# A gated delta stage whose clears, second matrices, gates, solving and low parts are placed anew

## The chip, the cores and the metric

The kernel runs on one core of a Trainium2 chip. The metric is the device time of one launch in microseconds, the median of the runs shown. Six instruction streams work side by side: TensorE (PE; its weight loads are listed as PEld), VectorE (DVE), ScalarE (ACT), GpSimd (POOL) and SyncE (SP), which issues the transfers. They meet at semaphores; on each engine instructions run in the order written.

## The reference

One encoder block for two requests of 256 tokens, width 1024, all in float32. What matters here is the gated delta net (GDN), 8 heads, forward and backward, chunks of 64 in the reference (the kernel takes chunks of 128):

```
a_low = where(strict, einsum('bhnid,bhnjd->bhnij', kb, k) * gam, 0)
t_inv = triangular_solve(a_low + eye, eye, lower=True, unit_diagonal=True)
u = t_inv @ vb ;  w = t_inv @ (kb * exp(dec))
v_new = u - w @ s ;  o = q_dec @ s + (q k^T * gam) @ v_new ;  s = s * last + k_dec^T @ v_new
```

Beside it stand a state-space scan (SSD) and gates: 16 tiles of `sigmoid`-gate inputs, each a product of the normed tokens (1024 x 512) with 128 columns of `w_gates`. Behind them come the merge and a mixture of 16,384 experts, which takes most of the time.

## The kernel before

Products of full precision are made of three passes: each operand is split in a high part (fp32r, an ACT copy) and a low part (what is left, a subtraction `low`). A gate tile q is so handled by the class `SideGates`: SP loads its weights (`load`), ACT makes the high part (`high`), DVE the low part (`low`, 128 x 1024), PE does 24 matmuls of 128 x 512 (`pe`, which waits for `low_done` of the tile before its first), ACT copies the result out (`copy`), SP stores it. Gates 0 to 8 run beside the SSD scan; gates 9 to 15 beside the gated delta stage.

`gdn_stage` does the 8 heads in four trips of two (the code's i = 0 to 3; called first to fourth trip here). A trip holds four lanes (2 heads x 2 requests). For each trip:

- `matrices(i)`: PE sums decays (`sums`), ACT takes exponentials (`decays`, L1335), PE makes key products, POOL masks (`masks`, L1422), DVE builds the matrix to invert (`build`, L1485, L1487) and weighs the query part (`weigh`, L1472). The second trip's matrices are made ahead of the first trip, into the same PSUM banks 0 to 3 as the first's.
- The 16 x 16 blocks on the diagonal go by DRAM to 64 partitions (`blocks_to_partitions`: store L1273, load L1275), are inverted by substitution in 28 lower steps (`lower_step`, L1245, L1248) and 28 upper steps (`upper_step`, L1260, L1263), two chains that do not depend on each other, and come back (`solved_to_rows`: store L1283, load L1287). For the first trip DVE does the lower and POOL the upper steps; for the later trips POOL does both, alternating: 8 of each between other work of the trip before, the other 20 of each behind it.
- Three levels double the inverted blocks from 16 to 128. In each level PE transposes (L1618), DVE masks (`first_part`, L1511), PE multiplies (L1625), ACT copies (y, L1384), POOL masks the other side (`second_part`, L1447), PE multiplies (L1635), DVE merges into the inverse (L1521). PE's last lane of L1635 waits for the merge of lane 0, since they share a bank.
- The tail: splitting of the inverse (DVE L1495, L1525, POOL L1456), products u (L1648), states (L1655), k and q times state (L1664), z on DVE (L1532, L1535), w (L1673), outputs (L1679).

Gate matmuls are fillers between these: `beside(first, last)` puts matmuls 0 to 10 of a gate behind the third level's transposes, 11 to 17 ahead of L1648, 18 to 20 ahead of its last lane, 21 to 23 ahead of the last lane of L1673. In the fourth trip the fillers are products of the next stage (`merge_tile`, weights `first_w`, split in four pieces by ACT and DVE). `clear(q)` zeroes a 3 MB part of the DRAM table `g_dense` for the experts; eight of them are issued from SP's queue in this stage.

## Time and profile before

| | us |
|---|---|
| median of 3 runs | 2179.52 (2178.13 to 2179.73) |
| the profiled execution's own time | 2178.18 |
| its span, first to last instruction | 2176.4 |
| PE busy | 2130.5 (98%) |
| DVE, POOL, ACT busy | 1445.3, 1060.2, 896.9 |
| gated delta stage, first `sums` to last filler | about 353 to 558 |

The share of busy time is a mean over stages. Matmul ends are modelled, so PE's idle time in a stretch is read from its timeline, and the time lost is the idle time in brackets together with stretches at a lower granted clock. Starts are microseconds from the span's start.

### The profile page before, as it was taken

The page shows a single profiled execution, that of the slowest core. Times are in us where ns is not written, and L with a number is a line of the kernel's source. Part 1 is how long each engine was busy: PE and PEld are TensorE (multiplying, and loading weights), DVE is VectorE, ACT ScalarE, POOL GpSimd, SP SyncE. Part 2 cuts the span into 40 slices and gives each one's busy share as a digit, 9 for nine tenths or more (in the row PEclk, how much of TensorE's full clock was granted, in tenths as well). Part 3 has the DMA queues.
Part 4 walks back from the last instruction along what each step waited for, and adds up shares of the span by engine and source line. Part 5 has one row for each costly group of instructions (what it writes and reads, how often), then busy time and mean ns, then how long its engine had stood idle before and what let it go on. Part 6 is the DMA issues. An engine that isn't in the chain of part 4 may idle for free.

```text
span 2176.4 us, 28736 instructions
## 1 busy us (share of the span) xinstructions
PE 2130.5 (98%) x10112; PEld 1780.0 (82%) x10112; DVE 1445.3 (66%) x3511; ACT 896.9 (41%) x1457; POOL 1060.2 (49%) x978
## 2 busy tenths in 40 slices
PE   8999999899999999999999999999999999999998
PEld 6888888788788888888888888888888888888886
DVE  4655597665452520877888888852368887887883
ACT  5555496444343332433333333433233333333342
POOL 3433202755243443366666666665167665555500
PEclk9999999999999999999999999999999999999999
DMA  4222255458423322244444444465579999999940
GB/s 178 79 98 78 77 177 167 120 181 308 155 97 116 116 78 97 93 144 145 146 144 144 149 142 145 141 213 190 188 283 396 371 373 360 348 352 361 358 154 39
DMA packets 186507, 408.32 MB, mean 188 GB/s; under 512 B 36112, under 2 KB 119440, under 8 KB 176048
## 3 DMA queue, kind: packets, MB, share of 16 engines
q1 hardware_dynamic: 151600, 339.82, 45.0%
q0 software_dynamic: 34816, 67.41, 8.4%
q8 instruction: 42, 0.69, 0.1%
q14 instruction: 49, 0.40, 0.1%
HBM read 339.00 MB, written 68.16 MB: 187 GB/s over the span
## 4 chain that ended last, share of the span: by engine, by line
PE 72%; DVE 1%; ACT 1%; issue 0%; DVEq 0%; SPq 0%
PE ps L1785 13%; PE ps L177 11%; PE ps L179 11%; PE ps L178 11%; PE ps L2870 8%; PE ps L2869 8%; PE ps L2871 8%; PE ps L2128 1%; DVE down_v_low_sb L2692 0%; ACT merge_high_sb L1741 0%; PE ps L1875 0%; ACT ffn_norm_scaled_sb L2016 0%; DVE h_sb L1834 0%; DVE down_w_ple_proj_low_sb L2738 0%; DVE merge_low_sb L1746 0%
## 5 line engine op out<-in xcount | busy, mean ns | idle before, releaser
L2376 POOL DMA_INDIRECT g_dense<-up_gates_summed_sb,up_gate_at_sb x384 | 424.2, 1105 | 249.8 <-issue 206.6
L177 PE MATMUL ps<-n_high_sb,up_u_high_sb 128*128 128x512 f32 x1024 | 398.4, 389 | 0.0
L179 PE MATMUL ps<-n_high_sb,up_u_low_sb 128*128 128x512 f32 x1024 | 398.3, 389 | 0.0
L178 PE MATMUL ps<-n_low_sb,up_u_high_sb 128*128 128x512 f32 x1024 | 398.3, 389 | 0.0
L2869 PE MATMUL ps<-down_v_high_sb,down_w_high_sb 128*128 128x512 f32 x768 | 298.8, 389 | 0.0
L2871 PE MATMUL ps<-down_v_high_sb,down_w_low_sb 128*128 128x512 f32 x768 | 298.8, 389 | 0.0
L2870 PE MATMUL ps<-down_v_low_sb,down_w_high_sb 128*128 128x512 f32 x768 | 298.8, 389 | 0.0
L2785 ACT ACTIVATE down_v_high_sb<-down_v_sb 128x1024 fp32r<-128x1024 f32 x120 | 125.8, 1048 | 312.7 <-PE ps L2871 293.2
L2219 DVE TENSOR_TENSOR up_u_low_sb<-up_u_sb,up_u_high_sb 128x1024 fp32r<-128x1024 f32 x128 | 156.3, 1223 | 143.2 <-ACT up_u_high_sb L2395 123.1
L2601 POOL DMA_INDIRECT expert_rows_sb<-expert_v,chosen_expert_sb x128 | 156.6, 1223 | 165.6 <-DVE h_sb L2651 65.7
L2407 ACT ACTIVATE up_gelu_sb<-ps 128x512 f32<-128x512 f32 x128 | 76.5, 598 | 388.7 <-PE ps L179 250.2
L179 PEld LDWEIGHTS ps<-n_high_sb,up_u_low_sb 128*128 128x128 f32 x1024 | 192.2, 188 | 40.0
L178 PEld LDWEIGHTS ps<-n_low_sb,up_u_high_sb 128*128 128x128 f32 x1024 | 192.2, 188 | 39.9
L177 PEld LDWEIGHTS ps<-n_high_sb,up_u_high_sb 128*128 128x128 f32 x1024 | 192.2, 188 | 39.8
L2633 DVE TENSOR_TENSOR down_v_low_sb<-down_v_sb,down_v_high_sb 128x1024 fp32r<-128x1024 f32 x124 | 151.4, 1221 | 85.6 <-ACT down_v_high_sb L2785 68.8
L2591 POOL DMA_INDIRECT down_picked_gelu_sb<-a_dense,chosen_gelu_at_sb x128 | 145.9, 1140 | 72.8 <-issue 72.8
L2869 PEld LDWEIGHTS ps<-down_v_high_sb,down_w_high_sb 128*128 128x128 f32 x768 | 144.1, 188 | 30.0
L2871 PEld LDWEIGHTS ps<-down_v_high_sb,down_w_low_sb 128*128 128x128 f32 x768 | 144.1, 188 | 29.9
L2870 PEld LDWEIGHTS ps<-down_v_low_sb,down_w_high_sb 128*128 128x128 f32 x768 | 144.1, 188 | 29.8
L782 DVE SCALAR_TENSOR_TENSOR channels_sb<-ps,column_params_sb,channels_sb 128x510 f32<-128x510 f32 (+1 forms) x120 | 89.7, 747 | 97.7 <-ACT channels_sb L660 94.8
L516 POOL TENSOR_TENSOR w_low_sb<-w_slots_sb,w_high_sb 128x2048 fp32r<-128x2048 f32 x19 | 87.7, 4614 | 136.7 <-ACT w_high_sb L612 136.7
L1746 POOL TENSOR_TENSOR merge_low_sb<-first_slot_sb,merge_high_sb 128x2048 fp32r<-128x2048 f32 x18 | 83.8, 4656 | 142.5 <-ACT merge_high_sb L1741 142.5
(399 smaller groups left out, 4302.2 us busy)
## 6 DMA issues: line engine op xcount, KB each, us to landing
up_u_sb<-expert_u SPq DMA_DIRECT2D x128, 512.0 KB
down_v_sb<-expert_v SPq DMA_DIRECT2D x32, 2048.0 KB
a_dense<-up_gelu_sb SPq DMA_DIRECT2D x128, 256.0 KB
g_dense<-nought_sb SPq DMA_DIRECT2D x8, 3072.0 KB, 14.7
down_gelu_sb<-a_dense SPq DMA_DIRECT2D x32, 768.0 KB
down_gates_sb<-g_dense SPq DMA_DIRECT2D x32, 768.0 KB
w_slots_sb<-w_conv SPq DMA_DIRECT2D x19, 1024.0 KB, 4.8
gate_w_sb<-w_gates SPq DMA_DIRECT2D x16, 512.0 KB, 4.5
```

The source lines that it names most:

```text
L177: pe.matmul(out, ah, bh, start=k == 0, stop=False)
L178: pe.matmul(out, ah, bl, start=False, stop=False)
L179: last = pe.matmul(out, al, bh, start=False, stop=k == n - 1)
L1785: last = pe.matmul(m.ps[:, banks(f), :], a[u], b[v], start=kt == 0 and n == 0, stop=kt == KT - 1 and n == 2)
L2219: dve.tensor_tensor(ul[:, n, :, :], u[:, n, :, :], bits32(uh[:, n, :, :]), ALU.subtract).then_inc(low, 1)
L2376: pool.indirect_dma_start(cells, at, summed[:, tt, k:k + 1], None).then_inc(stored[tt], 16)
L2591: pool.indirect_dma_start(picked[:, u, k:k + 1], None, gelus, at).then_inc(gelu_in[n % 2], 16)
L2601: pool.indirect_dma_start(m.rows[:, s, :], None, experts, at).then_inc(row_in[s], 16)
L2633: dve.tensor_tensor(vl[b][:, j, :], v[:, b, j, :], bits32(vh[b][:, j, :]), ALU.subtract).then_inc(v_low, 1)
L2869: pe.matmul(m.ps[:, q, :], wh[b][:, j, t], vh[b][:, j, c], start=start, stop=False)
L2870: pe.matmul(m.ps[:, q, :], wh[b][:, j, t], vl[b][:, j, c], start=False, stop=False)
L2871: return pe.matmul(m.ps[:, q, :], wl[b][:, j, t], vh[b][:, j, c], start=False, stop=stop)
```

## The change

Seven things in one edit. (1) `clear(0)` moves from ahead of the first trip's block transfers to behind the second's, beside `clear(1)`. (2) The second trip's matrices get banks 5, 6, 0, 1 (`matrix_bank`), so that lanes 0 and 1 no longer wait for the first trip's weighing; the helper half-banks move to bank 4; PE makes them behind 12 instead of 24 matmuls of gate 9, ACT's exponentials come ahead of gate 10's high part, and POOL's masks ahead of the first trip's solving. PE starts the first trip when the last lane of the second trip is weighed. (3) Gates 9, 10, 11 use the two pairs of weight tiles in turn (`slot`); gate 9's high and low part are made inside the scan; gate 11 is done whole ahead of the first trip, which then has no fillers. (4) The last 20 lower steps for the fourth trip go to DVE, where they stand between the third trip's splitting and its z; POOL keeps the upper steps. (5) In the second and third trip the gate's low part is made in two halves of 128 x 512, in level 2 and in level 3. (6) In the third trip a third of the gate's matmuls is kept back: 16 are fillers, 8 come at the trip's end. (7) In the fourth trip the pieces' low parts go from DVE to POOL.

```diff
     def slot(self, q):
-        return q % 2 if q < KT else 2 * (q == KT + 2)
+        return q % 2 if q < KT + 4 else 0
...
-    def low(self, eng, q):
+    def low(self, eng, q, half=None):
...
+        last = eng.tensor_tensor(low[:, ks, :], self.w[:, ks, :], bits32(high[:, ks, :]), ALU.subtract)
+        if half != 0:
+            last.then_inc(self.low_done, 1)
...
+        gates.high(act, len(UNITS) + GATE)
         first_steps()
...
+    matrix_bank = lambda i, u: (5, 6, 0, 1)[u] if i == 1 else u
...
-    AHEAD = 14
+    AHEAD = 12
...
-        clear(0)
         blocks_to_partitions(0)
+        gates.load(sp, GATE + 2)
         gates.store(sp, GATE)
-        gates.load(sp, GATE + 2)
         solved_to_rows(0)
         blocks_to_partitions(1)
         gates.store(sp, GATE + 1)
+        clear(0)
         clear(1)
...
-        gates.high(act, GATE)
         decays(0)
         for u in U:
             make_steps(1, u)
+        decays(1)
         gates.high(act, GATE + 1)
         gates.copy(act, GATE)
-        decays(1)
...
         masks(0)
+        masks(1)
         ones(0)
         for n in range(SOLVE):
             upper_step(pool, 0, n)
-        masks(1)
...
+                if not ahead:
+                    for k in PIECES_HIGH[lv]:
+                        pool.wait_ge(piece_high, k + 1)
+                        pool.tensor_tensor(m.first_low[:, k, :], m.first_w[:, k, :], bits32(m.first_high[:, k, :]),
+                                           ALU.subtract).then_inc(piece_low, 1)
...
-                for n in range(n, SOLVE):
-                    lower_step(pool, i + 1, n, lower_part)
+                for n in range(SHARED, SOLVE):
+                    if i + 2 < TRIPS:
+                        lower_step(pool, i + 1, n, lower_part)
                     upper_step(pool, i + 1, n)
...
-                if i and ahead and lv == 1:
-                    gates.low(dve, at)
...
+                if i and ahead and lv:
+                    gates.low(dve, at, lv - 1)
...
+            if i + 2 == TRIPS:
+                for n in range(SHARED, SOLVE):
+                    lower_step(dve, i + 1, n, lower_part)
...
         matrices(0)
-        gates.pe(pe, GATE, 0, 3 * KT)
+        gates.pe(pe, GATE, 0, AHEAD)
         matrices(1)
+        gates.pe(pe, GATE, AHEAD, 3 * KT)
         gates.pe(pe, GATE + 1, 0, 3 * KT)
-        gates.pe(pe, GATE + 2, 0, AHEAD)
+        gates.pe(pe, GATE + 2, 0, 3 * KT)
...
             def beside(first, last):
+                if i + 2 == TRIPS:
+                    first, last = (x - x // 3 for x in (first, last))
...
+            if i + 2 == TRIPS:
+                gates.pe(pe, at, 2 * KT, 3 * KT)
```

SyncE ahead of the first trip, before: the store and load of the first trip's blocks (L1273, L1275) stand behind the clear of `g_dense`.

```order
L829 DMA gate_pre<-gate_out_sb 128x512 [waits gate_copied]
L825 DMA gate_w_sb<-w_gates 128x8x128 [waits gate_low_done]
L1267 DMA g_dense<-nought_sb 128x16x384
L1273 DMA diagonal_blocks_in<-gdn_matrix_sb 128x8x128 [waits gdn_blocks_loaded,gdn_matrix_built]
L1275 DMA gdn_blocks_sb<-diagonal_blocks_in 64x16x16 [waits gdn_matrix_stored]
```

SyncE there now, and on to the second trip's blocks:

```order
L827 DMA gate_w_sb<-w_gates 128x8x128 [waits gate_low_done]
L1286 DMA diagonal_blocks_in<-gdn_matrix_sb 128x8x128 [waits gdn_blocks_loaded,gdn_matrix_built]
L1288 DMA gdn_blocks_sb<-diagonal_blocks_in 64x16x16 [waits gdn_matrix_stored]
L827 DMA gate_w_sb<-w_gates 128x8x128 [waits gate_low_done]
L831 DMA gate_pre<-gate_out_sb 128x512 [waits gate_copied]
L1296 DMA diagonal_blocks_out<-gdn_blocks_sb 64x16x16 [waits gdn_noughts_stored,gdn_unit_diagonal_set,gdn_inverse_loaded,gdn_upper_steps,gdn_lower_steps]
L1300 DMA gdn_inverse_t_sb<-diagonal_blocks_out 128x8x128 [waits gdn_solved_stored]
L1286 DMA diagonal_blocks_in<-gdn_matrix_sb 128x8x128 [waits gdn_blocks_loaded,gdn_matrix_built]
L1288 DMA gdn_blocks_sb<-diagonal_blocks_in 64x16x16 [waits gdn_matrix_stored]
L831 DMA gate_pre<-gate_out_sb 128x512 [waits gate_copied]
L1280 DMA g_dense<-nought_sb 128x16x384 x2
L827 DMA gate_w_sb<-w_gates 128x8x128 [waits gate_low_done]
```

The clear has left its place ahead of the blocks; two clears now stand together ahead of gate 12's load.

GpSimd ahead of the first trip, before: behind the last solving steps (L1260, L1263) come the second trip's masks (L1422).

```order
L1260 TENSOR_TENSOR gdn_upper_products_sb<-gdn_blocks_sb 64x14 [waits gdn_upper_steps]
L1263 TENSOR_TENSOR gdn_blocks_sb<-gdn_blocks_sb,gdn_upper_products_sb 64x14 [waits gdn_upper_steps]
L1422 TENSOR_TENSOR gdn_tokens_sb<-gdn_v_new_sb,squares_sb 128x512 [waits gdn_decayed] x4
L1447 TENSOR_TENSOR gdn_second_part_sb<-gdn_inverse_t_sb,gdn_halves_sb 128x256 [waits gdn_inverse_loaded,gdn_halves_loaded]
```

GpSimd now, where the first trip's solving starts:

```order
L1441 TENSOR_TENSOR gdn_tokens_sb<-gdn_v_new_sb,squares_sb 128x512 [waits gdn_decayed] x4
L1445 MEMSET gdn_blocks_sb 64x16 [waits gdn_blocks_loaded]
L1273 TENSOR_TENSOR gdn_upper_products_sb<-gdn_blocks_sb 64x14 [waits gdn_blocks_loaded]
```

The four masks of the second trip's lanes stand ahead of the whole solving.

VectorE in levels 2 and 3 of the second trip, before:

```order
L1511 TENSOR_TENSOR gdn_first_part_sb<-ps,gdn_halves_sb 128x256 [waits gdn_inv_turned] x4
L846 TENSOR_TENSOR gate_low_sb<-gate_w_sb,gate_high_sb 128x1024 [waits gate_high_done]
L1521 COPY_PREDICATED gdn_inverse_t_sb<-squares_sb,ps 128x256 [waits gdn_p_done] x4
L1511 TENSOR_TENSOR gdn_first_part_sb<-ps,gdn_halves_sb 128x256 [waits gdn_inv_turned] x4
L1521 COPY_PREDICATED gdn_inverse_t_sb<-squares_sb,ps 128x256 [waits gdn_p_done] x2
```

VectorE there now:

```order
L1536 TENSOR_TENSOR gdn_first_part_sb<-ps,gdn_halves_sb 128x256 [waits gdn_inv_turned] x4
L849 TENSOR_TENSOR gate_low_sb<-gate_w_sb,gate_high_sb 128x512 [waits gate_high_done]
L1541 COPY_PREDICATED gdn_inverse_t_sb<-squares_sb,ps 128x256 [waits gdn_p_done] x4
L1536 TENSOR_TENSOR gdn_first_part_sb<-ps,gdn_halves_sb 128x256 [waits gdn_inv_turned] x4
L849 TENSOR_TENSOR gate_low_sb<-gate_w_sb,gate_high_sb 128x512 [waits gate_high_done]
L1541 COPY_PREDICATED gdn_inverse_t_sb<-squares_sb,ps 128x256 [waits gdn_p_done] x2
```

The semaphore `low_done`, for which PE's first filler waits, now rises with the second half, behind the four masks of level 3.

## Rows read from the trace of the kernel before

**Rows 1.** TensorE's timeline around the first trip (start us, us, instruction, [idle before <-releaser]).

```profile
355.98 1.13 PE L1569 MATMUL ps<-channels_sb 128*128 128x256 f32 x4 [0.53 <-ACT gdn_v_new_sb L1335]
...
366.82 1.89 PE L1562 MATMUL ps<-gdn_steps_sb,squares_sb 128*128 128x256 f32 x8
...
391.12 1.11 PE L1618 MATMUL ps<-squares_sb,gdn_inverse_t_sb 128*128 128x128 f32 x4 [5.30 <-DMA gdn_inverse_t_sb<-diagonal_blocks_out]
...
399.98 1.14 PE L1618 MATMUL ps<-squares_sb,gdn_inverse_t_sb 128*128 128x128 f32 x8
...
404.67 1.15 PE L1618 MATMUL ps<-squares_sb,gdn_inverse_t_sb 128*128 128x128 f32 x8
```

**Rows 2.** ScalarE's timeline: the last exponential of the second trip's matrices.

```profile
372.29 0.60 ACT L1335 ACTIVATE gdn_v_new_sb<-ps 128x512 f32<-128x512 f32 x1 [1.13 <-PE ps L1562]
```

**Rows 3.** GpSimd's timeline, the first trip's solving and the second trip's masks.

```profile
374.32 0.21 POOL L1260 TENSOR_TENSOR gdn_upper_products_sb<-gdn_blocks_sb 64x14 f32<-64x14 f32 x1
...
381.24 1.14 POOL L1260 TENSOR_TENSOR gdn_upper_products_sb<-gdn_blocks_sb 64x44 f32<-64x44 f32 x1
...
384.52 4.96 POOL L1422 TENSOR_TENSOR gdn_tokens_sb<-gdn_v_new_sb,squares_sb 128x512 f32<-128x512 f32 x4
```

**Rows 4.** VectorE's timeline, the first trip's solving and the second trip's build.

```profile
381.04 1.21 DVE L846 TENSOR_TENSOR gate_low_sb<-gate_w_sb,gate_high_sb 128x1024 fp32r<-128x1024 f32 x1
385.84 0.61 DVE L1485 SCALAR_TENSOR_TENSOR gdn_matrix_sb<-gdn_tokens_sb,small_sb,ps 128x128 f32<-128x128 f32 x2 [3.58 <-POOL gdn_tokens_sb L1422]
...
394.48 1.41 DVE L1511 TENSOR_TENSOR gdn_first_part_sb<-ps,gdn_halves_sb 128x256 f32<-128x256 f32 x4
```

**Rows 5.** SyncE's timeline: the transfers that it issues, 360 to 400 us.

```profile
363.96 0.37 SPq L1273 DMA_DIRECT2D diagonal_blocks_in<-gdn_matrix_sb  x1
371.29 0.63 SPq L1275 DMA_DIRECT2D gdn_blocks_sb<-diagonal_blocks_in  x1
...
384.62 0.63 SPq L1283 DMA_DIRECT2D diagonal_blocks_out<-gdn_blocks_sb  x1
...
393.92 0.36 SPq L1273 DMA_DIRECT2D diagonal_blocks_in<-gdn_matrix_sb  x1
397.11 0.62 SPq L1275 DMA_DIRECT2D gdn_blocks_sb<-diagonal_blocks_in  x1
```

**Rows 6.** Stretch at the fourth trip's start: busy time per engine, granted clock, DMA, GB/s.

```profile
521.00:527.00 6.00, 5.96 (x41) 5.97 (x42) 2.86 (x7) 2.57 (x6) 3.41 (x5) 0.74 0.99 403
```

**Rows 7.** TensorE's timeline in the first, second and third trip and at the fourth's start.

```profile
413.18 0.61 PE L1648 MATMUL ps<-channels_sb,gdn_inverse_parts_sb 128*128 128x128 f32 x4
...
448.31 0.68 PE L1635 MATMUL ps<-gdn_second_part_sb,gdn_inverse_parts_sb 128*128 128x128 f32 x4 [1.35 <-DVE gdn_inverse_t_sb L1521]
...
449.74 0.48 PE L864 MATMUL ps<-n_high_sb,gate_high_sb 128*128 128x512 f32 x1
...
452.37 1.95 PE L1625 MATMUL ps<-gdn_first_part_sb,gdn_matrix_sb 128*128 128x128 f32 x16
...
521.04 1.97 PE L1618 MATMUL ps<-squares_sb,gdn_inverse_t_sb 128*128 128x128 f32 x8 [2.60 <-DMA gdn_inverse_t_sb<-diagonal_blocks_out]
...
526.98 1.15 PE L1618 MATMUL ps<-squares_sb,gdn_inverse_t_sb 128*128 128x128 f32 x8
```

**Rows 8.** VectorE's timeline in the second and third trip.

```profile
446.59 1.22 DVE L846 TENSOR_TENSOR gate_low_sb<-gate_w_sb,gate_high_sb 128x1024 fp32r<-128x1024 f32 x1 [2.08 <-ACT gate_high_sb L839]
...
449.37 1.41 DVE L1511 TENSOR_TENSOR gdn_first_part_sb<-ps,gdn_halves_sb 128x256 f32<-128x256 f32 x4
...
509.74 0.35 DVE L1532 SCALAR_TENSOR_TENSOR gdn_first_part_sb<-ps,gdn_neg_decay_sb,channels_sb 128x128 f32<-128x128 f32 x1 [4.14 <-PE ps L1664]
```

**Rows 9.** SyncE: the store with which the solved blocks of the fourth trip leave.

```profile
514.21 0.60 SPq L1283 DMA_DIRECT2D diagonal_blocks_out<-gdn_blocks_sb  x1
```

**Rows 10.** DMA issues from 380 to 470 us: count, KB each, median us from issue to landing.

```profile
gate_w_sb<-w_gates SPq DMA_DIRECT2D x3, 512.0 KB, 13.1
```

**Rows 11.** ScalarE's timeline ahead of the fourth trip.

```profile
515.89 2.44 ACT L1379 ACTIVATE gdn_k_dec_sb<-channels_sb,gdn_decays_sb 128x128 f32<-128x128 f32 x8
```

More of the change, by code:

```diff
@@ L1128, in vector @@
                 limits(*following)
-                gates.low(dve, i + 1 + GATE)
+            gates.low(dve, i + 1 + GATE)
             finish(g, s)
@@ L1311, in sync @@
                     sp.dma_start(m.first_w[:, k, :], m.ins["w_gates"][0][:, k * CW:(k + 1) * CW]).then_inc(piece_in[k], 16)
+            if i == 0:
+                gates.store(sp, at)
             solved_to_rows(i + 1)
-            gates.store(sp, at)
+            if i:
+                gates.store(sp, at)
             if i + 2 < TRIPS:
@@ L1373, in scalar @@
             last_trip = i + 1 == TRIPS
+            if i == 0:
+                gates.copy(act, GATE + 2)
             for u in U:
@@ L1411, in scalar @@
                 last.then_inc(vn_done, 1)
-            if not last_trip:
+            if i and not last_trip:
                 gates.copy(act, at)
@@ L1495, in lower @@
             dve.tensor_tensor(invt[u][:, 0:2, :], lane(inverse, u), pair(sq(m, "le")), ALU.mult).then_inc(split_done[u], 1)
-        gates.low(dve, GATE)
         build(0)
@@ L1568, in key_products @@
             for c in range(TS):
-                last = pe.matmul(whole(u)[:, c * L:(c + 1) * L].rearrange("p (a n) -> p a n", a=2),
+                last = pe.matmul(m.ps[:, matrix_bank(i, u), c * L:(c + 1) * L].rearrange("p (a n) -> p a n", a=2),
                                  channels(i, u, 0, c), keys_and_queries(i, u, c), start=True, stop=True)
@@ L1610, in tensor @@
                         pe.wait_ge(inverse_in, 16 * (i + 1))
-                        if not only:
+                        if i == 0:
+                            pe.wait_ge(weighed, by_lane(LAST, 2))
+                        elif not only:
                             pe.wait_ge(weighed, by_lane(u, i + 2))
```

62 lines of the change are left out of this document (32 added, 30 removed).

## The prediction

> **What bounds the kernel now.** I read the page first: PE is busy for 98% of the span, and its chain runs through PE almost everywhere. Total PE work does not change (the same matmuls, in another order), so the change can only move PE's idle time and its slow stretches. Next I read PE's timeline over the gated delta stage with the idle time in brackets, and for each gap the timelines of the engine named. The reader is to see four places. Ahead of the first trip PE stands still for 5.30 us for the solved blocks and then has no full work until the second trip's matrices are weighed: its first level, from 391.12 to 399.98, takes 8.9 us, where the next takes 4.69 [rows 1]. In the second trip PE waits 1.35 us for a merge that stands behind the gate's low part on DVE [rows 7, 8]; the third trip repeats it. Ahead of the fourth trip it waits 2.60 us for the blocks, and works the first level in 5.94 us [rows 7], in a stretch whose granted clock averages 0.74, so partly at the lower of its two levels, 1.2 instead of 2.4 GHz [rows 6]. The rest of the kernel is shifted as a whole by what happens here: the expert stages behind it are PE without gaps.
>
> **Part 1, the start of the first trip (clears, banks, masks, gates).** PE's sums for the second trip begin at 366.82. Now 12 gate matmuls fewer stand ahead; eleven take 449.74 to 452.37, so 0.24 us each [rows 7] and 2.9 us in all. PE's wait of 0.53 us ahead of the first key products goes as well [rows 1], since ACT makes gate 9's high part in the scan. So these matrices come 3.4 us earlier: the last exponential ends at 372.29 + 0.60 - 3.4 = 369.5 [rows 2], the last mask (4.96 / 4 = 1.24 us each [rows 3]) at 370.8.
>
> The blocks are not what is late then. Their store took 363.96 to 371.29 = 7.3 us with the clear ahead of it, and 3.2 us for the second trip with none (393.92 to 397.11) [rows 5]; without the clear they land 4.1 us sooner, at 370.2 at the latest. Behind the masks POOL is free at 370.8. But gate 10's high part now follows the exponentials on ACT (to 370.5, by an estimate of 1 us), so its low part, 1.2 us on DVE, ends at 371.7, and DVE's lower steps are queued behind it. POOL is held as well: its step at 381.24 takes 1.14 us, against 0.21 for its first step, while DVE's low part runs from 381.04 [rows 3, 4]. Both chains so start at about 371.8, 2.5 us earlier than at 374.32. POOL needed 374.32 to 384.52 = 10.2 us with one such stall [rows 3]; it meets one again (gate 11's low part): 382.0. From SP's store to PE's start lie 384.62 to 391.12 = 6.5 us [rows 1, 5]: the inverse is in at 388.6. DVE ends its lower steps after 6.7 us (374.3 to 381.04) at 378.5, gate 11's low part at 379.7, and the build, 385.84 to 394.48 = 8.64 us [rows 4], at 388.3. PE now waits for the last weighed lane, so the two legs meet at 388.5.
>
> Then the first level: at best 4.69 us [rows 1], at worst the 5.94 of the fourth trip, which also came out of a gap of this length [rows 7]. It ends at 393.2 or 394.5 instead of 399.98. The early end is capped: the second trip's blocks leave when its last lane is built, 388, and POOL's level 2 needs them about 6 us later, 394. I take 5.8 us gained, bounds 2.5 (the solving's shift alone) and 8.
>
> The ten matmuls of gate 11 that leave the first trip now lie in PE's idle time ahead of it. Inside the trip they mostly lay on waits as well: only the three ahead of 413.18 [rows 7] delayed anything, 0.7 us. Gate 9's low part costs nothing in the scan, where DVE waits for PE; without that cover it is 1.2 us. Sum of part 1: -6.5 us.
>
> **Part 2, the halves.** On DVE the low part begins at 446.59 and takes 1.22 us [rows 8]; half of it ahead of lane 0's merge saves 0.55 us of the 1.35. But the second half now follows the masks of level 3, and PE's first filler waits for it. Before, that filler started at 449.74 with no wait [rows 7]. Now: DVE's masks start at 449.37 - 0.55 = 448.8, take 1.4, the half 0.65: the filler starts at 450.85, 1.1 us later, and L1625 and the rest of the trip stand behind it on PE. That is a loss of 1.1 us in the second and in the third trip: +2.2 us. Bounds 0 (if the half were done by the time) and 3.
>
> **Part 3, the third trip.** Three fillers fewer in level 3 give 0.7 us. The eight kept back take 1.9 us of the 2.60 us gap. The 20 lower steps on DVE take 20 x 0.24 (6.7 us / 28) = 4.8 us, up to 5.5; DVE was idle there for 4.14 us up to 509.74 [rows 8]. So z is late by 0.7 to 1.4 us and the last w product with it, some 0.7 us after the fillers that are gone. The blocks leave about 3 us before 514.21 [rows 9], in time. Outputs end at 521.04 - 2.60 = 518.4, + 1.1 (part 2) - 0.7 + 0.7 = 519.5; with eight matmuls 521.4, against 521.04: +0.35. As part 2 has counted 1.1 of it, this part is -0.75.
>
> A rule speaks against this part. In the trace, DVE's whole low part does hold POOL (above), while the first trip's small lower and upper steps run side by side: 28 pairs in 10.2 us on POOL and 6.7 us on DVE [rows 3, 4]. The Trainium skill ("SBUF — State Buffer", "SBUF: two separate sides") says that the shared ports are an exclusive lock, and that a DVE operation with two SBUF inputs and a GpSimd operation block each other for the whole instruction. Here all 20 lower steps would have two such inputs; what that would cost is a rival below.
>
> **Part 4, the fourth trip.** Without the gap the clock should stay: 5.94 - 4.69 = 1.25 us at most. Most is given back: ACT must copy out gate 15, whose last matmul now is PE's last instruction ahead of the trip, and make k_dec (2.44 us [rows 11]) before its first y copy, about 3.1 us behind the trip's start where the copy was wanted after 1.65; 0.8 us of that reaches PE. The pieces' low parts, 128 x 512 like the masks, are 1.24 us each on POOL and stand ahead of its second parts, +0.3 to 0.9; DVE and the wait for its last merge are relieved by about as much. I take -0.2, bounds -1.5 and +1.
>
> **Sum.** -6.5 + 2.2 - 0.75 - 0.2 = -5.25 us. On the profiled execution's own 2178.18 that is 2172.9; the median of the runs shown lies 1.3 us above that execution, and I forecast against it: 2179.52 - 5.25 = 2174.3 us.
>
> **The rivals.**
> - *The halves cost nothing* (DVE is quicker behind level 3's masks, or PE's wait is hidden). For it: 1.35 us of wait is visible, and halves shorten it. Against it: the order of the rows. With part 2 at 0 the sum is -7.45 us, with the full 0.55 us saved twice -8.55; between them 2171.5. Chance 0.12.
> - *The steps exclude each other in the third trip.* By rows: 20 lower at 0.24 and 20 upper at about 0.3 one after the other are 10.5 us; z would start at 516 instead of 511, the trip ends 4 us later, less what the waits absorb: 3.3. Sum -1.9 us: 2177.6. It is the rule named above; the trace of the first trip speaks against it, where half the lower steps have two SBUF inputs. Chance 0.13.
> - *The start gains only the solving's shift*, 2.5 us or less, as a leg is longer than I have it (gate 11's load, issued only after gate 10's low part, holds DVE's build). Sum -2 us: 2177.5. Chance 0.15. That the edit does nothing at all is part of this case: each of its moves shows in the order of instructions.
> - *Slower: gate 12's load behind two clears.* Loads from here on took 13.1 us to land with one or two clears ahead [rows 10]. ACT makes gate 12's high part at the end of the first trip, ahead of the third trip's exponentials; I put that at about 11 us behind the last lane of L1648, 413.18 - 6.5 + 11 = 418. A later landing holds the second trip's end one for one. The clears are issued behind the second trip's blocks, at about 388 + 3.2 + 1 = 392; with 13.1 us for each of three transfers in a row gate 12 lands at 432, 14 us late: +8.7 us, 2188. It decides from 428 on. I expect 414, since the three lie on the same queue at once. Chance 0.04.
>
> **How the numbers follow.** Forecast 0.56 (-4 to -7 us, so 2172.5 to 2175.5), the rivals 0.12, 0.13, 0.15, 0.04. A difference of 0.2% is 4.4 us, about what a measurement of this kernel can tell from none. The forecast's own spread reaches that line: I give it 0.5 faster and 0.06 same. Faster 0.5 + 0.12 = 0.62; same 0.06 + 0.13 + 0.15 = 0.34; slower 0.04. The range takes in the halves' and the start's cases: 2171.0 to 2178.0.
>
> **What would show it.** L1644 (PE's transposes) of the first trip starting near 388.5; level 1 of it in 4.7 to 6 us; a new wait of PE's first gate matmul for DVE's `gate_low` in level 3 of the second and third trip, 1.5 to 1.8 us; the wait ahead of the fourth trip gone; DVE's z there near 511. Wrong I would be if the first trip started above 390, or below 386.

## The result, and the profile after

| | before | after |
|---|---|---|
| median of 8 runs each, us | 2179.01 (2178.13 to 2179.73) | 2185.05 (2183.04 to 2186.03) |
| ratio, 95% interval | | 1.0024 (1.0015 to 1.0033) |
| the profiled execution's own time, us | 2178.18 | 2184.71 |
| its span | 2176.4 | 2182.9 |

The forecast was 2174.3 us, with a range of 2171.0 to 2178.0. The kernel became 6.0 us slower, and all of it lies in the gated delta stage: from the first `sums` to the first product of the merge stage PE takes 217.82 us, 211.26 before. Behind it both traces show the same waits.

PE's waits in the stage, summed (us in total, times, longest us), are the way in:

```profile
PE ps L1661 <- ACT gdn_inverse_parts_sb L1403: 5.2, 2, 4.7
PE ps L869 <- DVE gate_low_sb L849: 4.0, 2, 2.0
PE ps L1644 <- DMA gdn_inverse_t_sb<-diagonal_blocks_out: 2.4, 1, 2.4
PE ps L1699 <- DVE gdn_tokens_sb L1558: 1.5, 3, 0.8
```

The waits for solved blocks fell from two (5.30 and 2.60) to one of 2.4, and the wait of 2.79 us for gate 10's low part, which the kernel before had at 382.31, is gone. In their place stand the three others of this list: for ScalarE's copies, for the gate's low part and for z. I take them in the order of the stage.

**First trip.** PE's timeline, which answers to [rows 1]:

```profile
363.36 1.89 PE L1585 MATMUL ps<-gdn_steps_sb,squares_sb 128*128 128x256 f32 x8
...
388.72 1.85 PE L1644 MATMUL ps<-squares_sb,gdn_inverse_t_sb 128*128 128x128 f32 x8 [2.38 <-DMA gdn_inverse_t_sb<-diagonal_blocks_out]
390.37 2.88 PE L1651 MATMUL ps<-gdn_first_part_sb,gdn_matrix_sb 128*128 128x128 f32 x16
397.90 3.78 PE L1661 MATMUL ps<-gdn_second_part_sb,gdn_inverse_parts_sb 128*128 128x128 f32 x16 [4.65 <-ACT gdn_inverse_parts_sb L1403]
401.47 1.57 PE L1644 MATMUL ps<-squares_sb,gdn_inverse_t_sb 128*128 128x128 f32 x8
```

The second matrices start at 363.36 (forecast 363.4), the trip at 388.72 (forecast 388.5). But level 1 then stands still for 4.65 us, and level 2 begins at 401.47, not at 394. ScalarE says why, with the queue of SyncE beside it:

```profile
379.88 0.60 ACT L857 ACTIVATE gate_out_sb<-ps 128x512 f32<-128x512 f32 x1 [2.63 <-PE ps L869]
394.65 0.60 ACT L857 ACTIVATE gate_out_sb<-ps 128x512 f32<-128x512 f32 x1 [14.17 <-DMA gate_pre<-gate_out_sb]
395.15 2.43 ACT L1398 ACTIVATE gdn_k_dec_sb<-channels_sb,gdn_decays_sb 128x128 f32<-128x128 f32 x8
397.48 1.17 ACT L1403 ACTIVATE gdn_inverse_parts_sb<-ps 128x256 f32<-128x256 f32 x4
```

```profile
382.26 0.64 SPq L1296 DMA_DIRECT2D diagonal_blocks_out<-gdn_blocks_sb  x1
384.81 0.38 SPq L1300 DMA_DIRECT2D gdn_inverse_t_sb<-diagonal_blocks_out  x1
387.89 0.37 SPq L1286 DMA_DIRECT2D diagonal_blocks_in<-gdn_matrix_sb  x1
391.10 0.61 SPq L1288 DMA_DIRECT2D gdn_blocks_sb<-diagonal_blocks_in  x1
391.76 0.66 SPq L831 DMA_DIRECT2D gate_pre<-gate_out_sb  x1
```

The edit has put gate 11's copy at the head of ScalarE's first trip (these lines of the change are not among the excerpts shown ahead of the prediction):

```diff
         for i in range(TRIPS):
             at = GATE + 2 + 2 * i
             last_trip = i + 1 == TRIPS
+            if i == 0:
+                gates.copy(act, GATE + 2)
```

There is one `gate_out`. Gate 11's copy may run when gate 10 is stored; gate 10 was copied at 380.5, but SyncE issues its store at 391.76, behind the second trip's blocks, whose store waits for VectorE's build (387.89) and whose load waits for that store to land (391.10). And the copy is now ScalarE's first instruction of the trip: k_dec and level 1's copies (L1403) are queued behind it. Before, no gate was copied in that place.

**Second and third trip.** VectorE's timeline in the second, which answers to [rows 8], and PE's with it, which answers to [rows 7]; the last row of the second fence is the third trip:

```profile
447.86 0.87 DVE L849 TENSOR_TENSOR gate_low_sb<-gate_w_sb,gate_high_sb 128x512 fp32r<-128x512 f32 x1 [2.08 <-ACT gate_high_sb L841]
...
450.30 1.40 DVE L1536 TENSOR_TENSOR gdn_first_part_sb<-ps,gdn_halves_sb 128x256 f32<-128x256 f32 x4
451.62 1.23 DVE L849 TENSOR_TENSOR gate_low_sb<-gate_w_sb,gate_high_sb 128x512 fp32r<-128x512 f32 x1
```

```profile
449.23 0.68 PE L1661 MATMUL ps<-gdn_second_part_sb,gdn_inverse_parts_sb 128*128 128x128 f32 x4 [1.00 <-DVE gdn_inverse_t_sb L1541]
449.75 1.15 PE L1644 MATMUL ps<-squares_sb,gdn_inverse_t_sb 128*128 128x128 f32 x8
452.91 0.50 PE L869 MATMUL ps<-n_high_sb,gate_high_sb 128*128 128x512 f32 x1 [2.01 <-DVE gate_low_sb L849]
...
454.96 0.63 PE L869 MATMUL ps<-n_high_sb,gate_high_sb 128*128 128x512 f32 x1
...
457.09 1.99 PE L1651 MATMUL ps<-gdn_first_part_sb,gdn_matrix_sb 128*128 128x128 f32 x16
...
502.82 0.50 PE L869 MATMUL ps<-n_high_sb,gate_high_sb 128*128 128x512 f32 x1 [2.01 <-DVE gate_low_sb L849]
```

The second half took 1.23 us, as much as the whole (1.22). The first filler waits 2.01 us, and from the fourth on the fillers of the second trip run at 0.43 us each instead of 0.23. Busy time, granted clock (third number from the end) and DMA by stretch:

```profile
452.00:454.00 2.00, 1.09 (x4) 0.95 (x5) 0.86 (x1) 0.00 (x0) 2.00 (x6) 0.94 1.03 370
454.00:456.00 2.00, 2.00 (x6) 1.51 (x6) 0.00 (x0) 0.00 (x0) 0.13 (x1) 0.50 1.03 372
456.00:458.00 2.00, 2.00 (x12) 1.71 (x11) 0.00 (x0) 0.23 (x1) 0.00 (x0) 0.71 1.03 364
```

Half of full speed is 1.2 GHz. The third trip had the same wait and kept its clock.

**The third trip's tail.** VectorE's first and last lower step and its first z:

```profile
511.27 0.29 DVE L1258 TENSOR_TENSOR gdn_lower_products_sb<-gdn_blocks_sb 64x50 f32<-64x50 f32 x1
...
517.46 0.17 DVE L1261 TENSOR_TENSOR gdn_blocks_sb<-gdn_blocks_sb,gdn_lower_products_sb 64x14 f32<-64x14 f32 x1
517.54 0.34 DVE L1555 SCALAR_TENSOR_TENSOR gdn_first_part_sb<-ps,gdn_neg_decay_sb,channels_sb 128x128 f32<-128x128 f32 x1
```

PE's tail of the third trip, and from 527.79 on the first level of the fourth trip and the start of its second:

```profile
514.16 3.74 PE L1690 MATMUL ps<-gdn_second_part_sb,channels_sb 128*128 128x128 f32 x32
518.71 0.71 PE L1699 MATMUL ps<-gdn_first_part_sb,gdn_inverse_parts_sb 128*128 128x128 f32 x4 [0.82 <-DVE gdn_tokens_sb L1558]
...
522.36 3.74 PE L1705 MATMUL ps<-gdn_v_new_sb,gdn_qk_sb 128*128 128x128 f32 x32
...
527.79 1.04 PE L1644 MATMUL ps<-squares_sb,gdn_inverse_t_sb 128*128 128x128 f32 x8
...
531.24 2.05 PE L1661 MATMUL ps<-gdn_second_part_sb,gdn_inverse_parts_sb 128*128 128x128 f32 x16 [0.50 <-ACT gdn_inverse_parts_sb L1403]
533.13 1.15 PE L1644 MATMUL ps<-squares_sb,gdn_inverse_t_sb 128*128 128x128 f32 x8
```

Before, the same two groups of products stood closer together:

```profile
508.64 3.74 PE L1664 MATMUL ps<-gdn_second_part_sb,channels_sb 128*128 128x128 f32 x32
...
514.70 3.74 PE L1679 MATMUL ps<-gdn_v_new_sb,gdn_qk_sb 128*128 128x128 f32 x32
```

Splitting ends at 511.3, the 20 steps take 6.3 us, and z is ready lane by lane only from 518. From L1690 to L1705 lie 8.20 us, 6.06 before. The fourth trip has no gap ahead of it, as meant, and a first level of 5.34 us instead of 5.94 [rows 7].

### The profile page after: what moved, and what is told of

The parts are those of the page before. It is cut to its first block, busy times and chain, and to the rows that moved or that the text cites. A ratio compares the mean times of both kernels' runs of the same rounds, so it can differ in the third digit from the quotient of the medians.

```text
span 2182.9 us, 28742 instructions
## 1 busy us (share of the span) xinstructions
PE 2134.1 (98%) x10112; PEld 1782.2 (82%) x10112; DVE 1451.6 (66%) x3529; ACT 896.6 (41%) x1457; POOL 1075.7 (49%) x962
## 4 chain that ended last, share of the span: by engine, by line
PE 72%; DVE 1%; ACT 1%; issue 0%; DVEq 0%; SPq 0%
PE ps L1813 13%; PE ps L177 11%; PE ps L178 11%; PE ps L179 11%; PE ps L2899 8%; PE ps L2897 8%; PE ps L2898 8%; PE ps L2156 1%; DVE down_v_low_sb L2720 0%; ACT merge_high_sb L1769 0%; PE ps L1903 0%; ACT ffn_norm_scaled_sb L2044 0%; DVE h_sb L1862 0%; DVE down_w_ple_proj_low_sb L2766 0%; DVE merge_low_sb L1774 0%
## 5 line engine op out<-in xcount | busy, mean ns | idle before, releaser
L2629 POOL DMA_INDIRECT expert_rows_sb<-expert_v,chosen_expert_sb x128 | 168.9, 1320 | 151.5 <-issue 60.3
```

Source lines behind the costliest of these rows:

```text
L2629: pool.indirect_dma_start(m.rows[:, s, :], None, experts, at).then_inc(row_in[s], 16)
```

## The experiments

Runs of the whole kernel spread over up to 14 us on some of the chips used, also of the kernel before (2177.7 to 2191.8); the last section shows one place where such time arises. So beside the ratio each experiment is read by the length of the stage in its trace, from the first `sums` to the first product of the merge. The changed kernel run again gave 217.84 against 217.82. Each length is that of one trace, and where an edit shifts PE's gaps, the clock behind a gap can fall or stay; that moved single stretches by 1.3 to 1.6 us, so each reading says where it happened. e8 to e11 have one timed run each, which bears no ratio.

| kernel | stage, us | median, us | before beside it | ratio (95%) |
|---|---|---|---|---|
| before | 211.26 | 2179.01 | | |
| changed | 217.82 | 2185.05 | 2179.01 | 1.0024 (1.0015 to 1.0033) |
| changed, again | 217.84 | 2185.33 | 2181.93 | 1.0013 (1.0000 to 1.0027) |
| e1 store first | 211.57 | 2179.05 | 2180.86 | 0.9991 (0.9981 to 1.0002) |
| e2 low whole | 212.84 | 2180.78 | 2180.86 | 1.0005 (0.9996 to 1.0014) |
| e3 = e1 + e2 | 207.75 | 2179.30 | 2180.86 | 0.9987 (0.9976 to 0.9999) |
| e4 steps on GpSimd | 215.79 | 2187.11 | 2180.86 | 1.0032 (1.0019 to 1.0045) |
| e5 = e1 + e2 + e4 | 203.97 | 2172.00 | 2181.93 | 0.9961 (0.9946 to 0.9975) |
| e6 = e5, second half earlier | 205.82 | 2177.46 | 2181.93 | 0.9976 (0.9960 to 0.9991) |
| e7 = e3, products in PSUM | 205.60 | 2176.60 | 2181.93 | 0.9972 (0.9956 to 0.9988) |
| e8 = e5, clear back | 207.61 | 2175.32 (1 run) | 2181.60 | |
| e9 = e5, none kept back | 206.40 | 2173.60 (1 run) | 2181.60 | |
| e10 = e5, pieces on VectorE | 205.31 | 2173.26 (1 run) | 2181.60 | |
| e11 = before + halves | 215.05 | 2182.85 (1 run) | 2181.60 | |
| e12 = e5, copy behind | 204.36 | 2172.52 | 2179.31 | 0.9967 (0.9955 to 0.9979) |
| e13 = e5, store earlier | 204.00 | 2171.36 | 2179.31 | 0.9965 (0.9951 to 0.9978) |

**The control.** 

> The changed kernel once more, beside the next ones on one chip, since the runs of the first four spread over 10 us. Every theory expects 4 to 8 us over the kernel before, and the same waits in the trace: 4.65 us in the first trip's level 1, 2.0 us ahead of the first gate matmul in the second and in the third trip, 0.8 + 0.3 + 0.3 us ahead of the third trip's w products. What differs from its first profile tells how much of a shift in other traces is chance: in the gated stage less than 0.5 us.

It came so; the waits were 4.65, 2.02, 2.01 and 0.81.

**e1.** 

> The changed kernel, with the store of gate 10 ahead of the second trip's block transfers on SyncE instead of behind them. Theory W (the first trip's lost time is ScalarE's first copy, that of gate 11, waiting for the store of gate 10, for which SyncE stands in line behind the second trip's blocks): the copy runs at about 387 instead of 394.65, PE's wait of 4.65 us ahead of level 1's second product goes, level 2 starts at 394.5 to 395.5 instead of 401.47, and the whole comes 6 to 7 us sooner, 2178 to 2179. Rival C (the clears are what is late: gate 12's load lands at 414.7 behind two clears, so an earlier first trip runs into it at its end): level 2 is as early, but ScalarE waits for gate 12's weights ahead of the third trip's exponentials, and only 2 to 4 us of it arrive at the second trip, 2181 to 2183. Rival D (the wait was due to something else in the first trip, as the k_dec work of 2.4 us on ScalarE): less than 2 us.

```diff
-        blocks_to_partitions(1)
         gates.store(sp, GATE + 1)
+        blocks_to_partitions(1)
         clear(0)
```

```profile
390.16 0.60 ACT L857 ACTIVATE gate_out_sb<-ps 128x512 f32<-128x512 f32 x1 [9.31 <-DMA gate_pre<-gate_out_sb]
390.65 2.43 ACT L1398 ACTIVATE gdn_k_dec_sb<-channels_sb,gdn_decays_sb 128x128 f32<-128x128 f32 x8
```

```profile
390.53 3.44 PE L1651 MATMUL ps<-gdn_first_part_sb,gdn_matrix_sb 128*128 128x128 f32 x16
393.76 2.23 PE L1661 MATMUL ps<-gdn_second_part_sb,gdn_inverse_parts_sb 128*128 128x128 f32 x16
395.83 1.15 PE L1644 MATMUL ps<-squares_sb,gdn_inverse_t_sb 128*128 128x128 f32 x8
```

The wait on PE is gone, level 2 starts 5.6 us sooner, the stage is 6.25 us shorter. Theory W holds. C and D fall: ScalarE made gate 12's high part at 417.9 with no wait, and PE was 6.3 us ahead at the third trip's matrices. Behind them the lower clock fell into the third trip instead of the second, 1.6 us each way. The copy came at 390.2, not at 387, since the store took 4.6 us to land, and level 2 started at 395.8, just behind the expected 394.5 to 395.5.

**e2.** 

> The changed kernel, with the gate's low part made whole in level 2 of the second and third trip again. Theory H (the second half behind level 3's masks holds the first filler by 2.0 us in both trips, and the clock falls behind that wait in the second trip): both waits of 2.0 us go, the wait for the merge is back to about 1.35 from 1.00 and 0.82, and the fillers of the second trip run at 0.23 us each instead of 0.43: 1.9 + 1.6 us in the second and 1.5 us less in the third trip, 4.0 to 5.0 us in all, 2180 to 2181. Rival (the clock's fall in the second trip comes with the later phase of the trip, not with the wait): the waits go but the slow fillers stay, 2.5 to 3.3 us, 2182.

```diff
-                if i and ahead and lv:
-                    gates.low(dve, at, lv - 1)
+                if i and ahead and lv == 1:
+                    gates.low(dve, at)
```

Both waits of 2.0 us are gone, the merge wait is 1.37 and 1.39, the fillers run at 0.23 us: 4.98 us of stage, at the upper end of theory H. The rival falls, as the slow fillers went with the waits.

**e3.** 

> The changed kernel, with both edits: gate 10's store ahead of the second trip's blocks, and the low parts whole in level 2. If the two losses are separate places on PE's path, the gains add: 10 to 12 us under the changed kernel, 2173 to 2175, which is 4 to 6 us under the kernel before. If a wait further on (gate 12's load, the solved blocks of the second or third trip) takes a part, 6 to 9 us, 2176 to 2179.

Both edits: 10.07 us of stage, where the single ones add up to 11.2. The difference is more than covered by a lower clock at the third trip's end: from its products k and q times state (L1690) to the fourth trip's start PE took 15.08 us, against 13.63 in the changed kernel, e1 and e2, with this stretch in between (granted clock third from the end):

```profile
509.00:512.00 3.00, 2.74 (x12) 2.55 (x13) 1.24 (x5) 1.23 (x4) 0.00 (x0) 0.59 0.24 69
```

The median does not show the gain (2179.3); in the traced run 5.4 us came back far behind the stage, see the last section.

**e4.** 

> The changed kernel, with the last 20 lower steps for the fourth trip on GpSimd again (eight matmuls still kept back). Theory Z (on VectorE the steps hold z until 517.5, and PE waits 0.82 + 0.32 + 0.32 us for it): those waits go, outputs start 1.5 us sooner; the solved blocks then leave as late as before (about 518.5), land at about 525.4, and the fourth trip starts behind them with the eight matmuls as cover, 0 to 1.5 us sooner: 2183.5 to 2185. Rival (without the help the blocks are late again): PE waits for them, about 1 us later than the changed kernel.

```diff
-                    if i + 2 < TRIPS:
-                        lower_step(pool, i + 1, n, lower_part)
+                    lower_step(pool, i + 1, n, lower_part)
...
-            if i + 2 == TRIPS:
-                for n in range(SHARED, SOLVE):
-                    lower_step(dve, i + 1, n, lower_part)
```

PE's waits for z are gone, and it now waits 0.69 us for the blocks ahead of the fourth trip: both answers are in the trace, and the stage is 2.03 us shorter. Late z costs PE more (8.20 against 5.92 us from L1690 to L1705) than the 1.46 us in brackets, as lane after lane runs at VectorE's pace; with the later blocks the fourth trip starts 1.6 us sooner, a little more than the 1.5 I allowed, and the rest arises in the fourth trip. The medians show none of this: 2187.11 is above the changed kernel's 2185.05 and above the 2183.5 to 2185 expected. The traced run lost 2.6 us behind the stage, and its chip was slower for the kernel before too (2180.86 against 2179.01).

**e5.** 

> The changed kernel with three edits: gate 10's store first, low parts whole, lower steps for the fourth trip on GpSimd. From the traces of the single edits (first product of the merge 5.9 us, 4.9 us and 2.2 us sooner than in the changed kernel; 10.0 us with the first two): theory A (the three are separate): 12 us sooner, at about 559.2, which is 5.6 us under the kernel before; total 3 to 7 us under it. Rival (with an earlier third trip GpSimd's chain of solving steps, which follows the clears' transfers and the blocks, is late again): PE waits for the blocks ahead of the fourth trip more than the 0.69 us that this edit alone showed, up to 2.6 us, and the stage ends only 10 to 11 us sooner.

The edits of e1, e2 and e4 together: 13.85 us less than the changed kernel, 1.8 more than theory A and 0.6 more than the three alone. It beats both kernels: 0.9961 (0.9946 to 0.9975). PE around its fourth trip's start:

```profile
513.48 0.39 PE L869 MATMUL ps<-n_high_sb,gate_low_sb 128*128 128x512 f32 x1
514.69 1.09 PE L1640 MATMUL ps<-squares_sb,gdn_inverse_t_sb 128*128 128x128 f32 x8 [0.81 <-DMA gdn_inverse_t_sb<-diagonal_blocks_out]
```

**e6.** 

> As the one before, but the low part in halves again, both in level 2: the first half ahead of the merges, the second behind them, ahead of level 3's masks. Theory H (the harm of the halves was only that the second stood behind level 3's masks): no wait of 2 us ahead of the first gate matmul (0 to 0.5 us), the merge wait 0.85 to 1.0 instead of 1.4 us, so 0 to 0.9 us less than with the whole low parts, over both trips. Rival (a half costs nearly as much as the whole, since each waits for GpSimd's instructions: 0.87 and 1.23 us against 1.22): level 3's masks are 1 us later, and with them its first products; 0.5 to 1.5 us more than with the whole.

```diff
-                    gates.low(dve, at)
+                    gates.low(dve, at, 0)
...
                     if lv == NL - 1 and u:
                         lower(i, u - 1)
+                if i and ahead and lv == 1:
+                    gates.low(dve, at, 1)
```

```profile
443.66 1.71 DVE L849 TENSOR_TENSOR gate_low_sb<-gate_w_sb,gate_high_sb 128x512 fp32r<-128x512 f32 x1
445.30 1.40 DVE L1535 TENSOR_TENSOR gdn_first_part_sb<-ps,gdn_halves_sb 128x256 f32<-128x256 f32 x4
```

The merge wait fell to 0.82, but the half took 1.71 us, and PE's first filler waited 1.16 us. The stage is 1.85 us longer than with the whole; 1.5 of it stands at the end of the fourth trip, the rest arises at the merge's first product. Halves lose in this place too, and the rival was right.

**e7.** 

> The changed kernel with gate 10's store first and whole low parts; the 20 lower steps of the third trip stay on VectorE, but their products go to a free half bank of PSUM instead of SBUF (behind a wait for lane 1's new values, which read that bank's other half). Theory X (the steps are slow because VectorE and GpSimd take turns where both instructions work in SBUF: 0.36 us a step, against 0.24 in the first trip, where the products lie in PSUM): the 20 steps take 4.8 to 5.2 us instead of 6.3, z starts at 505 to 505.5 instead of 506.4, the waits of 0.8 + 0.3 + 0.3 us ahead of the w products go or halve, and the stage ends 0.8 to 1.4 us sooner than with the two edits alone. Rival Y (the steps are slow for their size; the last 20 of 28 are as large as the rest): 0.33 us a step in PSUM too, and no gain.

```diff
+    third_ps = m.ps[0:SOLVED, 5, L:L + LOW * LOW // 4]
...
             if i + 2 == TRIPS:
+                dve.wait_ge(vn_done, by_lane(1, i * 2 + 1))
                 for n in range(SHARED, SOLVE):
-                    lower_step(dve, i + 1, n, lower_part)
+                    lower_step(dve, i + 1, n, third_ps)
```

VectorE's first step and first z, and one step between that answers to the changed kernel's of the same size:

```profile
500.45 0.29 DVE L1259 TENSOR_TENSOR ps<-gdn_blocks_sb 64x50 f32<-64x50 f32 x1 [0.66 <-ACT gdn_v_new_sb L1368]
...
501.26 0.20 DVE L1262 TENSOR_TENSOR gdn_blocks_sb<-gdn_blocks_sb,ps 64x54 f32<-64x54 f32 x1
...
505.43 0.34 DVE L1557 SCALAR_TENSOR_TENSOR gdn_first_part_sb<-ps,gdn_neg_decay_sb,channels_sb 128x128 f32<-128x128 f32 x1
```

20 steps in 5.0 us instead of 6.3, and z at 505.4. Theory X holds for the steps, Y falls: the same 64x54 step takes 0.33 us with its products in SBUF. The stage is 2.15 us shorter than e3's, but 1.45 us of that are the lower clock in e3's third trip. From L1690 (L1692 here) to the fourth trip's start e7 took 13.06 us against 13.63 with the full clock, so the products in PSUM are worth about 0.6 us of stage, less than the 0.8 to 1.4 expected: the first step waited 0.66 us for lane 1's new values, and PE still waited 0.26 + 0.32 + 0.32 us.

**e8.** 

> The changed kernel with the three edits (gate 10's store first, low parts whole, lower steps on GpSimd), and the first clear of 3 MB back ahead of the first trip's blocks. It prices the clear's move by itself. Theory A (with the clear the blocks land at about 373.3, and the solving, which without it starts at 370.8 on GpSimd and 371.8 on VectorE, is held by 1.5 to 2.5 us): first transposes at 390.5 to 391.5 instead of 389.2, and the stage ends 1.3 to 2.5 us later. Rival (the clear also holds the loads of gates 10 and 11, as they share its queue, and PE waits for gate 11's low part): 3 to 5 us later. Rival (the wait then lies on the last weighed lane anyway): less than 0.5 us.

```diff
+        clear(0)
         blocks_to_partitions(0)
...
-        clear(0)
         clear(1)
```

3.64 us more: the first rival's number, by another road. The blocks came at 375.7, not 373.3, so the solving was some 4 us late on both engines, and PE waited 3.10 us for gate 11's low part, because that stands behind the steps on VectorE, and not because its weights came late.

**e9.** 

> The changed kernel with the three edits, and no matmul of gate 15 kept back: all 24 are fillers in the third trip, as before. Theory A (the third trip gets longer by 3 fillers in level 3 and covers more of its own waits, and the fourth trip waits for the solved blocks with nothing to do): PE waits 2 to 2.8 us instead of 0.81 ahead of the fourth trip, which begins at the same time, 514.7, give or take 0.4, but its first level takes up to 1.3 us longer at the lower clock; stage end 0.5 to 1.5 us later. Rival (the kept-back matmuls gain nothing, because ScalarE's copy of gate 15 then stands at the fourth trip's start): within 0.3 us.

```diff
-                if i + 2 == TRIPS:
-                    first, last = (x - x // 3 for x in (first, last))
...
-            if i + 2 == TRIPS:
-                gates.pe(pe, at, 2 * KT, 3 * KT)
```

2.43 us more: outputs 1.1 us later, a gap of 2.52 us, the fourth trip's start 1.0 us later, and a first level of 6.06 us against 4.63. Theory A in kind, above it in size. So keeping work back is worth 1.0 us of time and, in this pair of traces, 1.4 us of clock; the clock part is not certain, since e11 below kept its clock behind such a gap.

**e10.** 

> The changed kernel with the three edits, and the low parts of the next stage's pieces back on VectorE. Theory A (on GpSimd they stand ahead of level 2's second parts and of the merge fillers): level 2 of the fourth trip takes 4.7 us again instead of 5.3, the wait of 0.55 us for first_low goes, and a wait of 0.8 us for VectorE's merge comes back: the stage ends 0.3 to 0.6 us sooner. Rival (an even trade, as I forecast by rows): within 0.2 us.

```diff
-                        pool.tensor_tensor(m.first_low[:, k, :], m.first_w[:, k, :], bits32(m.first_high[:, k, :]),
+                        dve.tensor_tensor(m.first_low[:, k, :], m.first_w[:, k, :], bits32(m.first_high[:, k, :]),
```

It stands behind level 2's and 3's masks, as before. The stage is 1.34 us longer, but 1.5 arose in the first trip's level 1, whose clock fell for longer here; from the fourth trip's start on it is 0.28 us shorter. That is between theory A and an even trade.

**e11.** 

> The kernel before with the low parts in halves in levels 2 and 3 and nothing else. It prices the halves in the surroundings for which I forecast them (+1.1 us in each of two trips, and 0.55 us of the merge wait saved). Theory H (each half waits for GpSimd's turns, so the second ends 2.0 us behind PE's transposes): PE's first filler waits 2.0 us in both trips, the merge wait falls from 1.35 and 1.45 to 0.9 or so, sums of the fourth trip and stage end 3.2 to 4.0 us later, and 0 to 3 us more if the clock falls behind the waits. Rival (in these surroundings the second half is as quick as 0.65 us): +2.2 us.

```diff
-                if i and ahead and lv == 1:
-                    gates.low(dve, at)
+                if i and ahead and lv:
+                    gates.low(dve, at, lv - 1)
```

Both waits of 2.02 us are there, with the fall of the clock in the second trip again: +5.13 us by the fourth trip's start, +3.79 in the stage. The 1.34 between came back in the fourth trip: after the same gap of 2.60 us the clock stayed at full speed this time.

**e12 and e13.** 

> The kernel with the three edits, and gate 11's copy on ScalarE moved behind level 1's first lot of copies, so that nothing of the first trip waits for gate 10's store any more. In that kernel the copy still waited, until 389.9, and the first copy of level 1 came at 392.7. Theory A (that is hidden: PE works through its first products at the lower clock until 393.3 anyway): the stage ends within 0.4 us of 557.4. Rival B (the late copies still hold PE, 1 to 1.7 us): level 2 starts at 393.5 to 394.2 instead of 395.1, and the stage ends 1 to 1.7 us sooner. Rival C (the copy behind level 1 delays the first merge's successors, as level 2's copies stand behind it): up to 0.6 us later.

> The kernel with the three edits, and gate 10's store one place further ahead, before the store of the first trip's solved blocks. It is ready at 380.5, the blocks at 382.3, so the store lands at about 383 and gate 11's copy waits for its matmuls alone, 386.4 instead of 389.9; level 1's copies are then early. Theory A: as above, within 0.4 us of 557.4, since that wait is hidden. Rival B: 1 to 1.7 us sooner. Rival D (the 256 KB ahead of the solved blocks delay them): first transposes 0.3 to 1 us later.

```diff
-            if i == 0:
-                gates.copy(act, GATE + 2)
...
+                if i == 0 and lv == 0:
+                    gates.copy(act, GATE + 2)
```

```diff
+        gates.store(sp, GATE + 1)
         solved_to_rows(0)
-        gates.store(sp, GATE + 1)
```

Neither is shorter than e5's 203.97 (204.36, 204.00), though level 1's copies came 1 to 2 us sooner: theory A. With the lower clock in level 1 what is left of the missed wait is hidden. It is not so without it. e6, which has e1's edit, kept full speed there, and PE then waited for the first copy:

```profile
393.42 2.05 PE L1659 MATMUL ps<-gdn_second_part_sb,gdn_inverse_parts_sb 128*128 128x128 f32 x16 [0.87 <-ACT gdn_inverse_parts_sb L1403]
```

Its level 1 took 5.8 us, e5's 5.9. Whether e12's or e13's edit gains something when the clock stays up no run shows.

## Why the prediction was wrong

It forecast the stage in four stretches; measured against it:

| stretch | forecast | measured |
|---|---|---|
| start to third trip's matrices (part 1) | -6.5 | +1.37 |
| from there to the fourth trip's matrices (half of part 2) | +1.1 | +3.50 |
| to the fourth trip's start (half of part 2, part 3) | +0.35 | +1.98 |
| fourth trip (part 4) | -0.2 | -0.29 |
| sum | -5.25 | +6.56 |

**Part 1 carries 7.9 of the 11.8 us.** Its steps up to PE's start were right: 363.4 and 388.5 forecast, 363.36 and 388.72 measured, and the two solving chains got going at the 371.8 that I had (VectorE's first step starts at 371.78). The start stayed inside the 386 to 390 that I had named as the sign, so that sign could not show this loss, which lies behind it. The failed step is "then the first level: at best 4.69 us, at worst the 5.94 of the fourth trip": I priced level 1 by PE's own pace and asked what ScalarE now has ahead of its copies only for the fourth trip (part 4), not for the first, where the same kind of copy had been put first. The order of SyncE, shown ahead of the prediction, has gate 10's store behind the second trip's blocks; I read it for the blocks and not for who waits for the store. e1 shows it: 6.25 us. Without the miss part 1 is -4.9 (e1) to -5.3 (e5). The other 1.2 to 1.6 us: in most traces with e1's edit level 1 took 5.8 to 6.3 us, because the gap of 2.4 to 2.9 us brought the lower clock or, where it did not (e6), the copies still came late; PE began 0.7 us later; and the fillers that left gave 0.5 us, since a wait of 1.50 us for VectorE's merge and splitting stood in their place, where before 0.59 was seen. I gave the clear's move no price of its own, as something else than the blocks would hold the solving; e8 shows 3.6 us.

**Part 2 was mis-sized.** The wait of the first filler for `gate_low` is where it was put, but I took 0.65 us for the half, by scaling. It took 1.23, so the wait was 2.0 us (1.5 to 1.8 forecast) and the fillers came 1.9 and 1.6 us later and not 1.1; the low clock behind the wait cost 1.6 us more in the second trip, which I had at nothing. e2 and e11 put the halves at 5 us over both trips, where I had 2.2 and an upper bound of 3.

**Part 3: z late, in place and sign, too small.** 4.8 us for 20 steps came from the first trip, where VectorE's products lie in PSUM. In SBUF it was 6.3 us, and z held PE's lanes apart: 2.1 us more from L1690 to L1705, where I had 0.7. The eight kept back did what they were for: without them (e9) the fourth trip starts 1.0 us later. The rival "steps exclude each other" named the right resource and the wrong size: z came 2.3 us late and not 5. It had added the two engines' steps up. In the trace of the changed kernel a lower and an upper step of 64x56 together took 0.36 us from start to start (VectorE 512.69 to 513.05, GpSimd 512.66 to 513.02), and GpSimd's step of that size took as long in the first trip (375.69 to 376.05), where VectorE's products lie in PSUM. So GpSimd kept its pace, and VectorE fell back to it.

**Part 4** met its number, -0.29, with ScalarE's wait of 0.50 us (forecast 0.8) and a wait of 0.56 us for the piece on GpSimd. That is in part luck: the trace of before had the lower clock behind its gap, and e11, with the same gap and the same fourth trip, did not and took 42.44 us, 1.05 less than the changed kernel's 43.49.

None of the rivals was it. The slower one looked at the clears' own queue; the clears did no harm, gate 12's weights landed at 414.7, ahead of 423.8 where ScalarE wanted them. Had I asked of every instruction put first on an engine what it waits for, I would have found the copy.

## What to carry over

When an edit puts an instruction first in an engine's stretch, follow its waits through the queue that must satisfy them: with one buffer, a copy waits for the store of the one before, and that store is issued only when everything that stands ahead of it in SyncE's order has been. Work split in two to free a consumer pays only if the last piece is still ahead of the first consumer, and even then it can lose (e6); a piece is priced in its own surroundings, not by scaling. Work kept back for a known gap of TensorE pays in time, and in clock as well where the gap would have brought the lower one.

## What the runs showed of the hardware

**VectorE and GpSimd in SBUF.** GpSimd's step while VectorE's half runs (501.52 to 502.77 in the changed kernel's third trip), and a step of the same size a little later, when the half is done:

```profile
502.18 0.70 POOL L1273 TENSOR_TENSOR gdn_upper_products_sb<-gdn_blocks_sb 64x44 f32<-64x44 f32 x1
...
503.77 0.27 POOL L1276 TENSOR_TENSOR gdn_blocks_sb<-gdn_blocks_sb,gdn_upper_products_sb 64x44 f32<-64x44 f32 x1
```

A half took 0.69, 0.87, 1.23, 1.25 or 1.71 us on VectorE, the longer ones where GpSimd had work in SBUF at the same time: the 1.71 us of e6 began 0.03 us behind a GpSimd operation of 0.72 us. The Trainium skill ("SBUF — State Buffer", "SBUF: two separate sides") says that a VectorE operation with two SBUF inputs and a GpSimd operation that reads SBUF hold the shared ports in turn, each for a whole instruction. e7 agrees: with one input in PSUM the adding half of the steps took 0.16 to 0.21 us each, against 0.17 to 0.34 us with both in SBUF, and 20 steps fall from 6.3 to 5.0 us.

**The clock behind a wait.** The same wait of 2.0 us on PE was followed by full speed in five cases (third trip of the changed kernel, the control, e4 and e11, second of e1), and by half speed for some 3 us in five (second trip of the changed kernel, the control, e4 and e11, third of e1). The gap of 2.60 us ahead of the fourth trip brought half speed in the kernel before and none in e11. So for each such gap a trace carries 1.3 to 1.6 us or nothing, and the length of the gap does not tell which. What does stays open. It need not be chance: the control repeated the changed kernel's outcome in both trips.

**A rare disturbance.** From the wait for `queries` (at 881) to the one near 2128, PE took 1247.03 to 1247.08 us in seven of the sixteen traces, and 0.4 to 6.2 us more in the others, with waits that no semaphore explains, all between 956 and 1019 us. Of e3, one of PE's rows, and of before and e3 one stretch (GB/s last):

```profile
965.88 0.40 PE L177 MATMUL ps<-n_high_sb,up_u_high_sb 128*128 128x512 f32 x1 [0.92 <-issue]
```

```profile
950.00:960.00 10.00, 10.00 (x46) 8.29 (x45) 7.72 (x40) 2.01 (x3) 7.87 (x8) 1.00 0.49 158
```

```profile
950.00:960.00 10.00, 10.00 (x46) 8.29 (x45) 2.46 (x9) 1.54 (x2) 6.41 (x8) 1.00 0.14 34
```

What it is stays open. Kernels that do the same there have it and have it not, so I take it for chance. Runs of one kernel spread by more than that (e3 from 2172.7 to 2184.2), but only one run of each has a trace, so that this is what spreads them is not shown.
